# Two transformer blocks on one core: the order of work inside the mixers is changed

## The edit

Mixer 1: ScalarE copies panel 2 (for the third rotation) ahead of the six relu units in place of behind them. VectorE runs the rounds of the two query tiles in turn, in place of one tile's 8 rounds behind the other's; the splits of chunks 12 and 13, before both ahead of the B logits, stand ahead of them and after their second unit, and the mask of the chosen keys is made behind them. Mixer 2: the pool and conv products stand after gate panel 8 in place of after all gate panels, and two gate panels (13 and 14) come behind them; the chunks and the order of the gate blocks follow, and so do the loads. In both mixers the transposes, splits and products of merged go by token, and ScalarE splits the last output chunk ahead of the second half of merged.

```diff
@@ to_q_raw, act_mix1
             splits(3)
+            to_q_raw(2)
             for u in range(6):
                 b, src = ready(("index", u))
                 ...
                 act.activation(relu[:, u % 2, :], src[:, :], ACT.Relu).then_inc(M.w_free[b], 1)
-            to_q_raw(2)
             splits(4)
@@ top_k, dve_mix1
-                for tile in range(TT):
-                    keys = P * (tile + 1)
-                    s = bias_c[:, tile, 0:keys]
-                    for rnd in range(TOPK // 8):
-                        if (tile, rnd) in between:
-                            dve_split(dve, ph, g, between[tile, rnd])
-                        stepped_wait()
-                        steady(dve)
-                        stepped(dve.max(max8[:, tile, :], s))
-                        stepped_wait()
-                        steady(dve)
-                        stepped(dve.match_replace(s, max8[:, tile, :], s, TAKEN))
+                for rnd in range(TOPK // 8):
+                    for what in between.get(rnd, ()):
+                        what()
+                    for tile in range(TT):
+                        stepped_before(1 if rnd or tile else 0)
+                        steady(dve)
+                        stepped(dve.max(max8[:, tile, :], tile_scores(tile)))
+                    for tile in range(TT):
+                        stepped_before(1)
+                        steady(dve)
+                        stepped(dve.match_replace(tile_scores(tile), max8[:, tile, :], tile_scores(tile), TAKEN))
@@ dve_mix1
-            top_k({(1, 0): 10, (1, 4): 11})
+            top_k({2: (lambda: dve_split(dve, ph, g, 10),), 6: (lambda: dve_split(dve, ph, g, 11),)})
             rope_copy(3)
-            splits(6)
-            logits("B")
+            dve_split(dve, ph, g, 12)
+            logits("B", {2: lambda: dve_split(dve, ph, g, 13)})
+            chosen()
             rope_copy(4)
@@ pe_mix1
-            freed(("mT", 0, 1))
             out_product(0, 32)
-            merged_transposes(1, 6)
-            out_product(1, 33)
-            freed(("mT", 1, 1))
+            out_product(1, 33, lambda: merged_transposes(1, 6, 0))
+            merged_transposes(1, 6, 1)
             out_product_end(34)
@@ out_product, out_product_end
                 for tok in range(TT):
+                    if n == 0:
+                        freed(("mT", 0, tok))
                     pe.wait_ge(M.m_free[par][tok], l * M.m_uses[par] + M.m_uses[par])
                     mm = pe_part(pe, slot(ph, chunk), m_banks(par)[tok], tok, 0, 4, True, False, xT_hi, xT_lo)
+                    if tok == 0 and between:
+                        between()
                 ...
                 for tok in range(TT):
+                    freed(("mT", 1, tok))
                     for n in range(2):
@@ pe_mix2
-            for i in range(7, 11):
-                panel(i)
+            panel(7)
+            panel(8)
             pool_product()
             conv_product()
+            panel(13)
+            panel(14)
             branch(15, "D", 0)
-            branch(16, "D", 1)
-            merged_transposes(0, 4)
-            freed(("mT", 0, 1))
+            branch(16, "D", 1, lambda: merged_transposes(0, 4, 0))
+            merged_transposes(0, 4, 1)
             out_product(0, WO_CHUNK)
-            merged_transposes(1, 6)
-            out_product(1, WO_CHUNK + 1)
-            freed(("mT", 1, 1))
+            out_product(1, WO_CHUNK + 1, lambda: merged_transposes(1, 6, 0))
+            merged_transposes(1, 6, 1)
             out_product_end(WO_CHUNK + 2)
@@ dve_mix2
             splits(8)
-            splits(9)
-            splits(10)
             dve_split(dve, ph, g, POOL_CHUNK, 512)
             dve_split(dve, ph, g, CONV_CHUNK)
-            pool_merge(11)
-            pool_merge(12)
+            pool_merge(9)
+            pool_merge(10)
+            dve_split(dve, ph, g, 20)
+            merge(11, 1, 0, 0)
+            dve_split(dve, ph, g, 21)
+            merge(12, 1, 1, 2)
+            splits(11)
             dve_split(dve, ph, g, ATTN_CHUNK)
-            merge(13, 1, 0, 0)
             dve_split(dve, ph, g, ATTN_CHUNK + 1)
-            merge(14, 1, 1, 2)
             dve_split(dve, ph, g, WO_CHUNK)
             merge(15, 0, 0, 4)
-            merge(16, 0, 1, 6)
-            merged_lo(0)
-            dve_split(dve, ph, g, WO_CHUNK + 1)
-            dve_split(dve, ph, g, WO_CHUNK + 2)
+            for tok in range(TT):
+                merge(16, 0, 1, 6, (tok,))
+                merged_lo(0, (tok,))
+            for i in range(1, 4):
+                dve_split(dve, ph, g, WO_CHUNK + i)
             merged_lo(1)
-            dve_split(dve, ph, g, WO_CHUNK + 3)
@@ act_mix1 (act_mix2 in the same way)
-            for i in range(28, 34):
+            for i in range(28, 33):
                 act_split(act, ph, g, i)
             merged_hi(0)
-            act_split(act, ph, g, 34)
+            for i in range(33, 36):
+                act_split(act, ph, g, i)
             merged_hi(1)
-            act_split(act, ph, g, 35)
```

More of the change, by code:

```diff
@@ L278, in build_program, with __init__ @@
         class Mixer:
-            def __init__(self, tag, jobs, order, total, last_chunk, ready_no, first_gate, first_branch):
+            def __init__(self, tag, jobs, order, total, last_chunk, ready_no):
                 self.ticket = {job: k for k, job in enumerate(jobs)}
@@ L711, in panel_chunk @@
             return 2 * i + 1 if i < 13 else 26 + i - 13
-        M1 = Mixer("m1_", jobs1, ORDER, 19, panel_chunk, {(i, 0): i + 1 for i in range(19)}, 7, 13)
+        M1 = Mixer("m1_", jobs1, ORDER, 19, panel_chunk, {(i, 0): i + 1 for i in range(19)})
         jobs2 = [("qk", 0, t) for t in range(TT)] + [("f",)] + [("qk", 1, t) for t in range(TT)] + [("c",), ("cT",)]
@@ L719, in build_program @@
         jobs2 += [("mT", n, t) for n in range(2) for t in range(TT)]
-        POOL_CHUNK, CONV_CHUNK, ATTN_CHUNK, WO_CHUNK = 22, 23, 24, 26
+        POOL_CHUNK, CONV_CHUNK, ATTN_CHUNK, WO_CHUNK = 18, 19, 24, 26
         def panel_chunk2(i):
[L723 to L727, removed]
+            later = {9: POOL_CHUNK, 10: POOL_CHUNK, 11: CONV_CHUNK, 12: CONV_CHUNK, 13: 21, 14: 23,
+                     15: ATTN_CHUNK, 16: ATTN_CHUNK + 1}
+            return 2 * i + 1 if i < 9 else later[i]
+        GATES_AT = {5: 4, 6: 5, 7: 2, 8: 3, 13: 0, 14: 1}
+        ready2 = {(i, 0): i + 1 for i in range(9)}
+        for at in ((9, 0), (9, 1), (10, 0), (11, 0), (11, 1), (12, 0), (13, 0), (14, 0), (15, 0), (16, 0)):
             ready2[at] = len(ready2) + 1
-        M2 = Mixer("m2_", jobs2, "D", 17, panel_chunk2, ready2, 5, 11)
+        M2 = Mixer("m2_", jobs2, "D", 17, panel_chunk2, ready2)
         SMALL_LOADS = 7
@@ L781, in panel @@
             def panel(i, n=PANEL):
+                first = M.last_chunk(i) - 1
                 for h in range(2):
-                    pe.wait_ge(lo_done, chunk_no(g, 2 * i + h) + RING)
+                    pe.wait_ge(lo_done, chunk_no(g, first + h) + RING)
                     for tok in range(TT):
@@ L786, in panel @@
                             pe.wait_ge(M.m_free[i % 2][tok], l * M.m_uses[i % 2] + i // 2)
-                        mm = pe_part(pe, slot(ph, 2 * i + h), m_banks(i)[tok], tok, 4 * h, 4, h == 0, h == 1, xT_hi, xT_lo, n)
+                        mm = pe_part(pe, slot(ph, first + h), m_banks(i)[tok], tok, 4 * h, 4, h == 0, h == 1, xT_hi, xT_lo, n)
                         if h == 1 and tok == 0:
@@ L826, in o_transposes, with branch_tile, branch, merged_transposes @@
                     mm.then_inc(M.w_ready[b], 1)
-            def branch(i, n, half):
+            def branch_tile(i, n, tok):
                 ch = M.last_chunk(i)
-                pe.wait_ge(lo_done, chunk_no(g, ch) + RING)
+                pe.wait_ge(M.m_free[i % 2][tok], l * M.m_uses[i % 2] + i // 2)
+                return pe_part(pe, slot(ph, ch), m_banks(i)[tok], tok, 0, 4, True, True, oT_hi[n], oT_lo[n])
+            def branch(i, n, half, between=None):
+                pe.wait_ge(lo_done, chunk_no(g, M.last_chunk(i)) + RING)
                 if half == 0:
                     freed(("oT", n, 1))
[L833 to L850, removed]
+                branch_tile(i, n, 0).then_inc(M.panel_ready, 1)
+                if between:
+                    between()
+                branch_tile(i, n, 1).then_inc(chunk_used, 1)
+            def merged_transposes(half, sums, tok):
+                b, dst = take(("mT", half, tok))
+                pe.wait_ge(merge_step, ml * 8 + (sums + tok + 1))
+                for q in range(4):
+                    c = half * PANEL + q * P
+                    mm = pe.transpose(dst[:, q * P:(q + 1) * P], merged[:, tok, c:c + P], ident)
+                mm.then_inc(M.w_ready[b], 1)
+            def out_product(n, chunk, between=None):
                 par = (M.total + n) % 2
@@ L937, in pe_mix1 @@
                 if i == 16:
[L938 to L940 removed]
```

(113 more changed lines are left out.)

4 lines of the change are left out of this document (1 added, 3 removed).

## What the kernel has to compute

```python
def hybrid_mixer(x, cos, sin, w_in, sink_b, w_br_a, w_br_b, w_br_c, w_out):     # mixer 1
    proj = x @ w_in
    (qa, ka, va, qb, kb, vb, qc, kc, vc, qi, ki, wi, ga, gb, gc) = jnp.split(proj, splits, axis=-1)
    o_a = dilated_attention(rope(qa), rope(ka), va)
    o_b, _ = banded_attention(rope(qb), rope(kb), vb, B_WINDOW - 1, sink_b)
    # index score of (query, key): sum over 8 heads of wi * relu(rope(qi) . rope(ki));
    # each query attends to its 64 best keys
    o_c = dsa_attention(rope(qc), rope(kc), vc, rope(qi), rope(ki), wi)
    merged = (sigmoid(ga) * (o_a @ w_br_a) + sigmoid(gb) * (o_b @ w_br_b)
              + sigmoid(gc) * (o_c @ w_br_c))
    return merged @ w_out

# mixer 2
proj = rmsnorm(x) @ w_in
q, k, v, f_logit, cx, cb, cc, px, gate_logit = jnp.split(proj, IN_SPLITS, axis=-1)
y_attn = forgetting_attention(rmsnorm(q), rmsnorm(k), v, logf) @ w_attn_out
y_conv = short_conv_mixer(cx, cb, cc, conv_w) @ w_conv_out
y_pool = pooling_mixer(px, pool_w, pool_scale)
merged = g[:, :, 0] * y_attn + g[:, :, 1] * y_conv + g[:, :, 2] * y_pool
x = x + merged @ w_o
```

## The kernel as it stood

| | before |
|---|---|
| median of 3 runs | 2157.45 us (2142.63 to 2161.37) |
| profiled execution | 2158.03 us, span 2156.2 us |
| granted TensorE clock, mean share | 0.982 |
| PE busy | 2068.8 us, 96% |
| PEld busy | 1828.6 us, 85% |
| DVE busy | 1246.2 us, 58% |
| ACT busy | 903.7 us, 42% |
| POOL busy | 272.7 us, 13% |
| HBM read | 355.85 MB, 166 GB/s over the span |

### One profiled run, no edit

How to read it: one execution, slowest core, us unless ns; L and a number is a source line. 1 busy time by engine, 2 the same in 40 slices (tenths; PEclk the granted TensorE clock), 3 DMA queues, 4 the chain that set the end, 5 groups by cost and what they waited for, 6 DMA issues and landing times.

```text
span 2156.2 us, 31391 instructions
## 1 busy us (share of the span) xinstructions
PE 2068.8 (96%) x12476; PEld 1828.6 (85%) x12476; DVE 1246.2 (58%) x1237; ACT 903.7 (42%) x1014; POOL 272.7 (13%) x209
## 2 busy tenths in 40 slices
PE   7998989999999999989999999899999999999999
PEld 6997768878998999767877999698789988878998
DVE  5555685566556555676557555664655465565554
ACT  4433445533343343435543434354443443634433
POOL 0000560020000000461011000410300002230000
PEclk9999999999999999999999999899999999999999
DMA  7555334455555655533445555345555553555553
GB/s 239 191 177 180 118 118 137 136 188 172 188 180 170 196 190 177 174 98 117 136 170 193 188 182 195 105 128 186 193 161 187 180 175 121 161 181 175 189 177 117
DMA packets 248901, 358.13 MB, mean 166 GB/s; under 512 B 24560, under 2 KB 164464, under 8 KB 248816
## 3 DMA queue, kind: packets, MB, share of 16 engines
q1 hardware_dynamic: 248816, 356.95, 50.6%
HBM read 355.85 MB, written 1.05 MB: 166 GB/s over the span
## 4 chain that ended last, share of the span: by engine, by line
PE 77%; DVE 9%; POOL 5%; issue 5%; ACT 2%; DMA 1%; SPq 0%; DVEq 0%; POOLq 0%; ACTq 0%
PE bankA L365 14%; PE bankA L367 14%; PE bankA L366 14%; PE bankO L365 10%; PE bankO L367 9%; PE bankO L366 9%; DVE w_lo L359 2%; POOL S_sb L1093 1%; PE bankO L815 1%; PE bankT L815 1%; ACT w_hi L349 1%; POOL rope_out L1120 1%; POOL rope_tmp L1125 1%; POOL rope_out L1133 1%; DVE bias_c L1259 1%
## 5 line engine op out<-in xcount | busy, mean ns | idle before, releaser
L359 DVE TENSOR_TENSOR w_lo<-w_raw,w_hi 128x2048 fp32r<-128x2048 f32 x330 | 767.1, 2333 | 491.1 <-ACT w_hi L349 491.1
L349 ACT ACTIVATE w_hi<-w_raw 128x2048 fp32r<-128x2048 f32 x330 | 624.6, 1900 | 538.1 <-PE bankA L367 422.4
L365 PE MATMUL bankA<-xT_hi,w_hi 128*128 128x256 f32 x1984 | 563.1, 284 | 0.0
L367 PE MATMUL bankA<-xT_hi,w_lo 128*128 128x256 f32 x1984 | 562.1, 283 | 0.0
L366 PE MATMUL bankA<-xT_lo,w_hi 128*128 128x256 f32 x1984 | 562.1, 283 | 0.0
L365 PEld LDWEIGHTS bankA<-xT_hi,w_hi 128*128 128x128 f32 x1984 | 380.8, 192 | 3.4 <-issue 0.7
L366 PEld LDWEIGHTS bankA<-xT_lo,w_hi 128*128 128x128 f32 x1984 | 380.7, 192 | 2.8
L367 PEld LDWEIGHTS bankA<-xT_hi,w_lo 128*128 128x128 f32 x1984 | 380.8, 192 | 0.0
L365 PE MATMUL bankO<-w_hi,xT_hi 128*128 128x512 f32 x480 | 191.7, 399 | 18.4 <-DVE xT_lo L414 7.3
L367 PE MATMUL bankO<-w_hi,hT_lo 128*128 128x512 f32 x480 | 189.8, 395 | 0.0
L366 PE MATMUL bankO<-w_lo,hT_hi 128*128 128x512 f32 x480 | 189.8, 395 | 0.0
(11 more groups left out here) (318 smaller groups left out, 2486.0 us busy)
## 6 DMA issues: line engine op xcount, KB each, us to landing
w_raw<-in_w_in_dram SPq DMA_DIRECT2D x184, 512.0 KB, 4.5
w_raw<-in_ffn_in_dram SPq DMA_DIRECT2D x176, 512.0 KB, 4.6
w_raw<-in_ffn_out_dram SPq DMA_DIRECT2D x88, 512.0 KB, 4.1
w_raw<-in_w_ffn_in_dram SPq DMA_DIRECT2D x88, 512.0 KB, 4.7
w_raw<-in_w_ffn_out_dram SPq DMA_DIRECT2D x44, 512.0 KB, 4.3
w_raw<-in_w_out_dram SPq DMA_DIRECT2D x16, 512.0 KB, 4.3
w_raw<-in_w_o_dram SPq DMA_DIRECT2D x16, 512.0 KB, 4.1
w_raw<-in_w_br_b_dram SPq DMA_DIRECT2D x8, 512.0 KB, 4.3
```

The source lines that it names most:

```text
L349: act.activation(cut(w_hi, slot(ph, i), n), cut(w_raw, i % RING, n), ACT.Copy).then_inc(hi_done, 1)
L359: dve.tensor_tensor(cut(w_lo, slot(ph, i), n), cut(w_raw, i % RING, n), cut(w_hi, slot(ph, i), n).bitcast(F32), ALU.subtract).then_inc(lo_ ...
L365: pe.matmul(dst, hi, whi, start=start, stop=False, skip_group_check=True)
L367: return pe.matmul(dst, lo, whi, start=False, stop=stop, skip_group_check=True)
```

## Forecast, written ahead of the run

The prediction took TensorE to bound the kernel, with 87 us idle in all. From 2157.45 us it took off 7 + 4 + 5 = 16 us of waits, giving about 2141 us, between 2125 and 2158.

## Timing with the edit

Change in run time: -1.6%.

The changed kernel takes 2119.54 us (median of 4 runs, 2116.96 to 2121.16), the kernel before 2156.97 us in the same comparison: a ratio of 0.9844, 95% interval 0.982 to 0.9868. That is faster by 37 us by the medians and clearly by over 1%.

The account below looks back on a forecast made before the run.

Parts of the forecast that it names:

- TensorE's 87 us of idle time: Whole kernel: TensorE busy 2068.8 of 2156.2 us, so a reordering that leaves every product in place can only win from 87 us.
- 7 + 4 + 5 = 16 us: Four mixers: gains at the rotated heads, B scores and tails, out of 28.9 us of TensorE waits, all else unmoved.
- the second term: B scores: 4 us, from top-64 rounds interleaved over two tiles and chunk 13 split between the logits, about halving 8.0 us.
- the third: Mixer tails: 5 us, half of 10.4, since TensorE does one token's product while the other is split.
- The copy for the third rotation ahead of the relu units: Rotated heads' transposes: GpSimd starts earlier, which should take most of a 10.5 us wait; 7 us.
- 8.0 us of waiting at the B scores: Scores waiting 5.5 us for the B logits and 2.5 us for the third rotation's copy; should about halve.
- 10.4 us: Tails: transposes of merged wait 6.9 us for GpSimd sums, the output product 3.5 us for the split; half to be won.
- the risk, up to 2168 us: Second mixers: earlier pool and conv meet unready inputs, weight splits come late; 10 us each, about 2168 us; slower 0.05.

## Review

### Why the prediction was wrong

**The main cause.** The change ends waits of TensorE for the rotated heads and at the tails of the mixers, 21.3 us of idle time net over the whole kernel, and it gains 15.5 us more because TensorE then runs its unchanged 12476 matmuls at a higher clock. Both parts were measured: idle 87.4 to 66.1 us, busy 2068.8 to 2053.3 us, span 36.8 us shorter. By the mean granted clock, 0.982 of 2156.2 us and 0.989 of 2119.4 us, TensorE lost about 39 and 23 us of full-speed time (an estimate), a difference that fits the 15.5.

**The step that failed.** The prediction set TensorE's 87 us of idle time as all that a reordering can win from, and summed wait lengths alone: it took the busy time as fixed. What it left out is the clock behind a wait, 15.5 us. With the clock at its upper level (granted 1.00, which is 2.4 GHz) the last 76 matmuls of a mixer 1 took 16.8 us, and 19.5 us where the granted clock fell to 0.5 (1.2 GHz) for part of them after a wait of 2.65 us. Filling that wait in the kernel before with matmuls of no use, with the producer as late as ever, brought the 19.5 back to 16.8 and 16.9 us, which shows the cost apart from the wait. That kernel as a whole gained only 2.6 us: its other waits stayed (11.9 us for the rotated heads alone), and two short ones opened behind the B scores. The Trainium skill (TensorE: Matmul & The Clock Gate, "What's actually happening") says that the clock has these two states and that the full one is released by activity; the levels in the records here agree.

**The sum of the waits, forecast at 7 + 4 + 5 = 16 us.** It measured 21.3, and with that alone the time would have come to about 2136 us, inside the range. That it came so near is partly luck: the second term gave nothing, the third was too small, and a few us of the 21.3 lie at waits that it did not name.

**The copy for the third rotation ahead of the relu units, forecast at 7 us.** Right in kind and a little small: the wait for the rotated heads fell by 9.3 us, from 10.5 to 1.2. With that copy put back alone the kernel took 2128.2 us, 8.6 us above the changed one, and waited 5.3 us there in each mixer 1.

**The top-64 rounds of the two tiles in turn and a weight split moved between the B logits, forecast at 4 us by halving 8.0 us of waiting at the B scores.** Not so: 8.0 us became 8.7. (Of the 8.0, the prediction put 2.5 down to the copy of the third rotation; the row names qb_T, the fourth.) VectorE takes up the B scores earlier, about 80 us after the mixer's start in place of 92, and there it now waits 3.1 us for TensorE; but TensorE has moved forward too, and waits a little further on, for banks that VectorE still reads. In the first mixer 1 the rounds, without the two weight splits among them, took 16.8 us before and 9.9 us after. The timelines of VectorE, the first max, the last replacement and the first reading of the B scores, before:

```profile
277.78 0.28 DVE L1256 MAX8 max<-bias_c 128x8 f32<-128x128 f32 x1
...
298.68 0.41 DVE L1259 MATCH_REPLACE8 bias_c<-max,bias_c 128x256 f32<-128x256 f32 x1
...
306.95 0.68 DVE L1278 SCALAR_TENSOR_TENSOR S_sb<-bankT,wide 128x512 f32<-128x512 f32 x1
```

and after, where one row holds the max of both tiles:

```profile
274.32 0.61 DVE L1266 MAX8 max<-bias_c 128x8 f32<-128x128 f32 x2
...
288.78 0.41 DVE L1270 MATCH_REPLACE8 bias_c<-max,bias_c 128x256 f32<-128x256 f32 x1
...
296.00 0.69 DVE L1294 SCALAR_TENSOR_TENSOR S_sb<-bankT,wide 128x512 f32<-128x512 f32 x1 [3.14 <-PE bankT L904]
```

So the rounds in turn cut about 7 us from VectorE in each mixer 1, of which TensorE saw little: with one tile after the other again, all else as changed, each mixer 1 was 1.8 us longer and the kernel took 2123.8 us, 4.2 us above the changed one, which the ratios to the kernel before don't tell apart from noise. With the split that stands among the logits moved behind two more of them the time did not fall (2122.4 us); the wait moved on to the next copy that VectorE makes.

**The tails by token (transposes, splits and products of merged taken one token tile at a time), forecast at 5 us.** Too small: their waits went from 10.4 us to none, and so did 3.2 us that were not counted (0.9 for sums in the other bank, 2.3 for a bank that a merge still read). About 2 us came back net behind the mixers 1: the next stage's first transposes wait longer for the normalised x (11.4 us in all, 7.1 before), and its first product waits less for the split of it (5.1, 7.3 before). With the tails put back alone the kernel took 2133.5 us, 13.9 us above the changed one.

**Pool and conv two panels earlier in mixer 2, forecast as the risk, up to 2168 us.** (The 2168 doesn't come out of its terms as they are given: 10 us in each mixer 2 lead from 2157 to 2177 us less what the mixers 1 win.) It was a gain: put back alone behind the gate panels the kernel took 2127.3 us, 7.8 us above the changed one, with a wait of 3.2 us for the last GpSimd sum in each mixer 2. The pooled window was ready in time, and no weight split came late. Earlier products let GpSimd's scaling and sums end before the tail; without them the tails by token run into those sums.

The four parts undone one at a time cost 13.9, 8.6, 4.2 and 7.8 us, 34.5 of the 37.4 us between the medians. They add up nearly, but each is known to a few us only: the medians come from different comparisons, in which the kernel before took 2157.0, 2155.6 and 2155.3 us, and one unchanged mixer 2 took 200.3 us in one trace and 203.6 in another.

### What to carry to other kernels

Where one engine is busy for 96% of the span, look at the granted clock of the stretches behind its waits before taking the idle time as the bound: a wait of 2.65 us cost 5.35 us here when the clock fell after it. A wait taken away at one place can show up at the next producer (some 2 of the tails' 13.6 us did, and the 8.0 us of waiting around the B scores only moved), so follow each one to the end of its stage. And two reorderings can need each other: in mixer 2 the tails by token met no wait for the sums where pool and conv stood early, and 3.2 us of it where they stood late.

### What was not expected of the hardware

The fall of the clock is no fixed price. In one run the same wait of 2.65 us in the two mixers 1 was followed once by 16.8 us at a mean clock of 1.00 and once by 19.5 us at 0.85. So a sum of such costs is an estimate at best.

VectorE and GpSimd slow each other. In the changed kernel the first index sums of VectorE run while GpSimd rotates (it is at work until 262.8 us), before they ran while it waited. VectorE's timeline, before and after:

```profile
258.00 2.74 DVE L1242 SCALAR_TENSOR_TENSOR bias_c<-pT,misc,bias_c 128x128 f32<-128x128 f32 x7
...
261.18 5.32 DVE L1242 SCALAR_TENSOR_TENSOR bias_c<-pT,misc,bias_c 128x256 f32<-128x256 f32 x7
```

```profile
258.89 5.26 DVE L1248 SCALAR_TENSOR_TENSOR bias_c<-pT,misc,bias_c 128x128 f32<-128x128 f32 x7
...
264.58 3.82 DVE L1248 SCALAR_TENSOR_TENSOR bias_c<-pT,misc,bias_c 128x256 f32<-128x256 f32 x7
```

Seven sums on 128 columns took 2.74 us alone and 5.26 us beside GpSimd. On 256 columns it is the other way round, 5.32 us before, when GpSimd had begun at 264.0 us, and 3.82 us after, when it had ended. In the changed kernel with only the copy for the third rotation put back, so that GpSimd waits again at that place, the figures of before return, 2.74 and 5.31 us:

```profile
258.49 2.74 DVE L1248 SCALAR_TENSOR_TENSOR bias_c<-pT,misc,bias_c 128x128 f32<-128x128 f32 x7
...
261.66 5.31 DVE L1248 SCALAR_TENSOR_TENSOR bias_c<-pT,misc,bias_c 128x256 f32<-128x256 f32 x7
```

GpSimd pays too: in the changed kernel its multiplication on 512 columns took 1.27 us at 254.73 us, and 2.80 us at 271.55 us beside a weight split of VectorE. VectorE's splits, then GpSimd's rows:

```profile
268.71 4.49 DVE L358 TENSOR_TENSOR w_lo<-w_raw,w_hi 128x2048 fp32r<-128x2048 f32 x2 [0.30 <-ACT w_hi L348]
```

```profile
254.73 1.27 POOL L1126 TENSOR_TENSOR rope_out<-q_raw,cos 128x512 f32<-128x512 f32 x1
...
271.55 2.80 POOL L1126 TENSOR_TENSOR rope_out<-q_raw,cos 128x512 f32<-128x512 f32 x1 [8.71 <-PE bankT L891]
```

The Trainium skill (SBUF — State Buffer, "Who interferes with whom") says that a VectorE instruction with two inputs in SBUF contends with a GpSimd instruction that reads SBUF, and that whichever is issued later blocks. These rows agree that both can be the slower one; that one blocks for the whole of the other's instruction can't be read from them.
